# Hybrid layer on one core: 256 tokens mixed ahead of the expert retrieval, 768 inside it

## What was changed

A copy of w_in and w_out is written to DRAM as 28 pieces of 128 columns (0.52 MB each), and the first gather waits for it. The prompt is mixed in four passes of 256 tokens. Pass 0 takes place ahead of the retrieval with the resident weights. Passes 1 to 3 are cut into 36 steps each, six steps to a round, and run in rounds 0 to 17 of the retrieval, each piece of the weights being loaded from the copy into a ring of two tiles. The eight V tiles take the place of w_out; the U ring has six tiles instead of eight. The mixing works feature-major up to x1, and one pair of PSUM banks serves it. The normalised h2 is no longer stored for the prompt: x1 is read back, scaled by VectorE, transposed, and scaled and shifted by ScalarE; the rows for the dots come from eight transposes back into PSUM in place of a copy by ScalarE. Mixing units of each engine are placed between quads on TensorE and after dots k = 2, 15, 18, 22, 26 and 30 on VectorE.

```diff
+PASS = 2 * P
+PASSES = SEQ // PASS
+CHUNKS_IN = IN_DIM // P
+ORDER = ([("v", 0), ("v", 1), ("c", 0), ("h", 0), ("b", 0), ("v", 2), ("v", 3), ("u", 0), ("u", 1),
+          ("c", 1), ("h", 1), ("b", 1), ("u", 2), ("u", 3), ("c", 2), ("h", 2), ("b", 2), ("c", 3), ("h", 3), ("b", 3)]
+         + [("o", d) for d in range(KD)])
+FIRST_COL = {"b": 0, "c": CONV, "h": 2 * CONV, "u": 3 * CONV, "v": 4 * CONV, "o": 0}
...
+        "w": nc.dram_tensor("w_pieces", (len(ORDER), P, KD, P), F32, kind="Internal").ap(),
...
+        v_all = ctx.enter_context(nc.sbuf_tensor("v_all", [P, KD * D], F32))
+        w_out = v_all[:, :].rearrange("p (k n) -> p k n", k=KD)
+        wsT = ctx.enter_context(nc.sbuf_tensor("wsT", [P, G, P], F32))
+        condition(nc, t, scratch, ident, w_in, w_out, wsT, keysT, h2_in)
+        mix_and_peer(nc, t, scratch, ident, w_in, w_out, wsT, w_q, spare, v_all, keysT, h2_in)
...
-        peer(nc, t, scratch, ident, w_q, spare, keysT, h2_in, h2_landed)
...
+    URING = 6
...
+    STEPS = 36
+    PIECES = len(ORDER)
+
+    AT = {("x", 0): 1, ("x", 1): 3, ("v", 0): 4, ("v", 1): 5, ("c", 0): 6, ("h", 0): 7, ("b", 0): 8, ("m", 0): 9,
+          ("v", 2): 9, ("v", 3): 10, ("u", 0): 11, ("u", 1): 12, ("c", 1): 13, ("h", 1): 14, ("b", 1): 15, ("m", 1): 16,
+          ("u", 2): 16, ("u", 3): 17, ("c", 2): 18, ("h", 2): 19, ("b", 2): 20, ("c", 3): 21, ("h", 3): 22, ("b", 3): 23,
+          ("o", 0): 24, ("o", 1): 25, ("o", 2): 26, ("o", 3): 27, ("o", 4): 28, ("o", 5): 29, ("o", 6): 30, ("o", 7): 31,
+          ("r", 0): 32, ("r", 1): 34}
+
+    def units_at(s):
+        return [unit for unit, at in AT.items() if at == s]
+
+    def step_at(n, i):
+
+        if 0 <= n < 6 * (PASSES - 1) and i >= 2:
+            return n // 6 + 1, n % 6 * 6 + i - 2
+        return None
+
...
+        w_ring = [sb(f"w_ring{i}", [P, KD, P]) for i in range(2)]
...
+        u_rows = spare + [sb(f"u_rows{s}", [P, D]) for s in range(len(spare), URING)]
+        v_rows = [v_all[:, s * D:(s + 1) * D] for s in range(RING)]
...
+            def load_piece(n):
+                sp.dma_start(w_ring[n % 2][:, :, :], scratch["w"][n % PIECES]).then_inc(w_landed[n % 2], 16)
...
+                    store_x1(p, 1)
+                for kind, i in units_at(s):
+                    if (kind, i) in ORDER:
+                        ahead = (p - 1) * PIECES + ORDER.index((kind, i)) + 2
+                        done, each = done_of[kind]
+                        if ahead < (PASSES - 1) * PIECES:
+                            sp.wait_ge(done, each * p + i + 1)
+                            load_piece(ahead)
...
+            for n, (kind, i) in enumerate(ORDER):
+                col = FIRST_COL[kind] + i * P
+                src, stored = (w_out, wout_stored) if kind == "o" else (w_in, win_stored)
+                sp.dma_start(scratch["w"][n], src[:, :, col:col + P]).then_inc(stored, 16)
+            sp.wait_ge(b_done, CB)
+            sp.wait_ge(win_stored, 16 * CHUNKS_IN)
+            sp.dma_start(w_q[:, :, :], t["w_q"][0].rearrange("(k p) n -> p k n", p=P)).then_inc(wq_landed, 16)
+            load_piece(0)
+            load_piece(1)
+            store_x1(0, 0)
+            store_x1(0, 1)
+            sp.wait_ge(x1_stored, 32)
+            sp.wait_ge(x1std_done, 2)
             load_x1(0)
-            sp.dma_start(h2_s[:, :], scratch["h2"][NB * P:(NB + 1) * P, :]).then_inc(hs_landed, 16)
-            for b in range(NB):
...
+                elif g >= URING:
+                    pool.wait_ge(dots_done, g - URING + 1)
+                pool.indirect_dma_start(u_rows[g % URING][:, :], None, t["expert_u"][0],
+                                        bass.IndirectOffsetOnAxis(ap=idx, axis=0)).then_inc(u_landed[g % URING], 16)
...
                     if n < ROUNDS:
                         if n == 0 and i == 0:
+                            pool.wait_ge(win_stored, 16 * CHUNKS_IN)
+                            pool.wait_ge(wout_stored, 16 * KD)
                             pool.wait_ge(u_half_ready, n + 1)
...
+            dve.wait_ge(const_done, CONSTS)
+            for s in range(STEPS):
+                if s == 0:
+                    x_norm(0, 0)
+                    x_norm(0, 1)
+                    dve.wait_ge(mods_landed, 16 * 6)
+                elif s != 2:
...
+                        at = step_at(n - 1, QUADS - 1)
+                        if at:
+                            mix(*at)
...
+                    if k in (15, 18, 22, 26, 30):
+                        at = step_at(n, 2 + (15, 18, 22, 26, 30).index(k))
+                        if at:
+                            mix(*at)
...
+            def weights(p, kind, i, k):
+
+                if p == 0:
+                    col = FIRST_COL[kind] + i * P
+                    return (w_out if kind == "o" else w_in)[:, k, col:col + P]
+                return w_ring[ORDER.index((kind, i)) % 2][:, k, :]
+
+            def piece_landed(p, kind, i):
+                if p:
+                    n = (p - 1) * PIECES + ORDER.index((kind, i))
+                    pe.wait_ge(w_landed[n % 2], 16 * (n // 2) + 16)
+
+            def project(p, kind, i, rhs):
+                piece_landed(p, kind, i)
+                for k in range(KD):
+                    last = pe.matmul(place(kind, i), weights(p, kind, i, k), rhs[:, k, :], start=(k == 0), stop=(k == KD - 1))
+                return last
+
+            def square_sums(p, d):
...
+            def rows_back(blk):
+
+                pe.wait_ge(h2T_done, 4 * blk + 4)
+                if blk:
+                    pe.wait_ge(dots_done, WIDE * 4 * blk)
+                for k in range(KD):
+                    last = pe.transpose(ps_x[:, k * P:(k + 1) * P], h2T_of(blk)[:, k, :], ident[:, :])
+                last.then_inc(x_kept, 1)
...
+            for s in range(STEPS):
+                mix(0, s)
...
+                    at = step_at(n, i)
+                    if at:
+                        mix(*at)
...
```

More of the change, by code:

```diff
@@ L980, in heads_of, with begun_in @@
             return range(min(first, HEADS * (NB + 1)), min(first + (2 if n < 20 else 3), HEADS * (NB + 1)))
+        def begun_in(n):
+            return next((hd // HEADS for hd in heads_of(n) if hd % HEADS == 0 and 0 <= n < ROUNDS), None)
         def v_place(g):
@@ L989, in v_place @@
                 return v_rows[j % RING], v_landed[j % RING], LAST // RING + j // (2 * RING) + 1
-            return u_rows[j % RING], u_landed[j % RING], (WIDE * ROUNDS + NS) // RING + j // (2 * RING) + 1
+            m, before = j % RING, (WIDE * ROUNDS + NS) // URING
+            return tail_rows[m], tail_landed[m], (before if m >= 2 else 0) + j // (2 * RING) + 1
+        w_landed = [sem(f"w_landed{i}") for i in range(2)]
+        win_stored = sem("win_stored")
+        wout_stored = sem("wout_stored")
@@ new lines, in mix_and_peer @@
+        wq_landed = sem("wq_landed")
+        feature_landed = sem("feature_landed")
+        mods_landed = sem("mods_landed")
+        x_landed = [sem(f"x_landed{i}") for i in range(2)]
+        xr_landed = [sem(f"xr_landed{i}") for i in range(2)]
+        act_own = sem("act_own")
+        mix_step = sem("mix_step")
+        xstd_done = sem("xstd_done")
+        x_normed = sem("x_normed")
+        xT_done = sem("xT_done")
+        hT_done = sem("hT_done")
+        v_done = sem("v_done")
+        v_dev_done = sem("v_dev_done")
@@ new lines, in mix_and_peer @@
+        vstd_done = sem("vstd_done")
+        v_normed = sem("v_normed")
+        mixed_done = sem("mixed_done")
+        mixed_kept = sem("mixed_kept")
+        c_done = sem("c_done")
+        c_copied = sem("c_copied")
+        h_done = sem("h_done")
+        z_done = sem("z_done")
+        b_done = sem("b_done")
+        conv_done = sem("conv_done")
+        u_done = sem("u_done")
+        gated_done = sem("gated_done")
+        o_done = sem("o_done")
+        o_kept = sem("o_kept")
+        ossq_done = sem("ossq_done")
@@ L992, in peer @@
+        ostd_done = sem("ostd_done")
+        r_done = sem("r_done")
+        x1_done = sem("x1_done")
+        x1std_done = sem("x1std_done")
+        x1_stored = sem("x1_stored")
+        h2_ready = sem("h2_ready")
+        state_stored = sem("state_stored")
         gains_landed = sem("p_gains_landed")
-        hs_landed = sem("hs_landed")
+        late_landed = sem("late_landed")
+        h2_landed = sem("h2_landed")
         x1_landed = sem("x1_landed")
         xs_landed = sem("xs_landed")
-        u_landed = [sem(f"u_landed{s}") for s in range(RING)]
+        u_landed = [sem(f"u_landed{s}") for s in range(URING)]
@@ new lines, in _ @@
+            load_x(0, 0, x_tile(0, 0), x_landed)
+            with nc.allow_non_contiguous_dma("feature-major vectors"):
+                for dst, n in ((scale1_f, SCALE1), (shift1_f, SHIFT1)):
+                    sp.dma_start(dst, mod[NS, n, :].rearrange("(k p) -> p k", p=P)).then_inc(feature_landed, 16)
+            load_x(0, 1, x_tile(0, 1), x_landed)
```

(246 more changed lines are left out.)

660 lines of the change are left out of this document (223 added, 437 removed).

## What the kernel has to compute

```python
h = rms_norm(x) * (1 + sc1) + sh1
b, c, hc, u, v = split(h @ w_in)                  # w_in 1024 x 2560, five groups of 512 columns
yc = b * conv3(c * hc)                            # causal, depthwise, width 3
ys = u * (tril(w_s[g]) @ group_norm(v) + b_s[g])  # inside chunks of 128 tokens, 4 groups
x1 = x + gt1 * rms_norm(concat(yc, ys) @ w_out)   # w_out 1024 x 1024
h2 = rms_norm(x1) * (1 + sc2) + sh2
# for each token and each of 8 heads: 16 of 16384 experts by product keys
q = h2 @ w_q; s = q . sub_keys; expert, g = top16(s)
act = gelu(expert_u[expert] . h2)                 # 128 rows of 4 KB a token
out = x1 + gt2 * rms_norm(sum(g * act * expert_v[expert]))   # 128 more rows a token
```

## Baseline

| what | value |
|---|---|
| median of three runs | 3348.87 us |
| span of the profiled execution | 3345.5 us |
| first normalisation of the prompt starts | 135.7 us |
| first instruction of the retrieval | 588.9 us |
| busy: TensorE, VectorE, GpSimd | 1762.1, 1988.0, 1963.9 us |
| moved | 1169.76 MB, mean 350 GB/s |
| moved by the gathers (q0) | 1092.49 MB |

### Its profile

The page is one execution under the profiler, slowest core; times in us unless marked ns, Lnnn a source line. Parts: engine busy times, 40 slices in busy tenths (PEclk is TensorE's granted clock), DMA queues, the critical chain, the costliest instruction groups (busy, mean ns, idle before and its releaser), DMA issues.

```text
span 3345.5 us, 24905 instructions
## 1 busy us (share of the span) xinstructions
PE 1762.1 (53%) x7584; PEld 699.0 (21%) x7594; DVE 1988.0 (59%) x5159; ACT 370.2 (11%) x948; POOL 1963.9 (59%) x2097
## 2 busy tenths in 40 slices
PE   5599998344444443444444444445554555554335
PEld 2244443211111111111111111112221222221001
DVE  0221412866666666666666666667777777777542
ACT  0202101100101010101010101010111111111001
POOL 0000000477777776777677777776777677776775
PEclk7799999666766666666666676676776776676556
DMA  9500204699999999999999999999999999999998
GB/s 366 216 0 32 76 0 157 240 409 409 407 407 406 407 405 404 406 405 407 407 407 403 403 403 409 407 406 398 409 406 405 406 404 399 409 406 387 408 409 337
DMA packets 327627, 1169.76 MB, mean 350 GB/s; under 512 B 38869, under 2 KB 45797, under 8 KB 325446
## 3 DMA queue, kind: packets, MB, share of 16 engines
q0 software_dynamic: 298832, 1092.49, 82.5%
q1 hardware_dynamic: 22230, 71.76, 5.8%
q10 hardware_dynamic: 6432, 3.90, 0.4%
HBM read 1154.54 MB, written 13.48 MB: 349 GB/s over the span
## 4 chain that ended last, share of the span: by engine, by line
DMA 34%; DVE 18%; POOL 16%; issue 8%; PE 6%; ACT 0%; POOLq 0%; DVEq 0%; ACTq 0%
DMA v_rows<-in_expert_v_dram,v_idx 14%; DMA wide<-in_expert_u_dram,u_idx 11%; DMA u_rows<-in_expert_u_dram,u_idx 9%; POOL v_rows L1104 8%; PE ps_y L1503 5%; POOL wide L1092 5%; DVE u_rows L1369 4%; DVE wide L1369 3%; POOL u_rows L1092 3%; DVE pick L1322 1%; DVE pick L1328 1%; DVE pick_f L1333 1%; DVE top_i L1287 1%; DVE top_i L1294 1%; DVE s_less L1285 1%
## 5 line engine op out<-in xcount | busy, mean ns | idle before, releaser
L1503 PE MATMUL ps_y<-v_rows,spread 128*32 128x512 f32 x4032 | 844.5, 982 | 1317.5 <-DMA v_rows<-in_expert_v_dram,v_idx 1317.1
L1104 POOL DMA_INDIRECT v_rows<-in_expert_v_dram,v_idx x1008 | 953.6, 946 | 423.7 <-issue 266.8
L1369 DVE CUSTOM_DVE_ANT_0 wide<-wide,ps_x 128x1024 f32<-128x1024 f32 x512 | 616.8, 1219 | 410.2 <-DMA wide<-in_expert_u_dram,u_idx 394.0
L1369 DVE CUSTOM_DVE_ANT_0 u_rows<-u_rows,ps_x 128x1024 f32<-128x1024 f32 x512 | 614.4, 1219 | 374.8 <-DMA u_rows<-in_expert_u_dram,u_idx 372.2
L1092 POOL DMA_INDIRECT wide<-in_expert_u_dram,u_idx x512 | 486.6, 950 | 182.0 <-issue 110.2
L1092 POOL DMA_INDIRECT u_rows<-in_expert_u_dram,u_idx x512 | 482.4, 942 | 164.6 <-issue 89.4
L1503 PEld LDWEIGHTS ps_y<-v_rows,spread 128*32 128x32 f32 x4032 | 164.9, 151 | 1870.0 <-issue 1860.7
L1446 PE MATMUL ps_a<-wide,h2T 128*128 128x256 f32 x1152 | 283.1, 401 | 7.6 <-ACT h2T L1141 6.5
L1446 PEld LDWEIGHTS ps_a<-wide,h2T 128*128 128x128 f32 x1152 | 224.7, 201 | 119.3 <-issue 80.6
L624 POOL DMA_DIRECT2D wide<-in_w_q_dram x1 | 0.9, 892 | 387.7 <-PE mix_pair L794 387.7
L794 PE MATMUL mix_pair<-hT,wide 128*128 128x512 f32 x512 | 220.8, 593 | 0.0
(11 more groups left out here) (237 smaller groups left out, 1595.3 us busy)
## 6 DMA issues: line engine op xcount, KB each, us to landing
ada_w<-in_w_ada_dram SPq DMA_DIRECT2D x12, 2048.0 KB, 15.3
v_rows<-in_expert_v_dram,v_idx POOLq DMA_INDIRECT x1008, 8.9
wide<-in_w_in_dram SPq DMA_DIRECT2D x8, 1280.0 KB, 24.3
x_in<-in_x_prompt_dram SPq DMA_DIRECT2D x16, 512.0 KB, 3.9
wide<-in_w_q_dram POOLq DMA_DIRECT2D x1, 8192.0 KB, 26.0
wide<-in_expert_u_dram,u_idx POOLq DMA_INDIRECT x512, 8.9
u_rows<-in_expert_u_dram,u_idx POOLq DMA_INDIRECT x512, 8.9
w_out<-in_w_out_dram SPq DMA_DIRECT2D x1, 4096.0 KB, 39.1
```

The source lines that it names most:

```text
L1104: pool.indirect_dma_start(home[:, :], None, t["expert_v"][0], bass.IndirectOffsetOnAxis(ap=idx, axis=0)).then_inc(landed, 16)
L1369: dve.tensor_tensor_reduce(rows[:, :], rows[:, :], x, 1.0, 0.0, ALU.mult, ALU.add, acc).then_inc(done, 1)
L1503: last = pe.matmul(ps_y[32 * j:32 * j + 32, c * HALF:(c + 1) * HALF], spread[n % 2][:, 32 * m:32 * m + 32], homes[j][0][:, c * HALF:(c + 1 ...
```

## Measured

New time over old: 0.953, so faster.

The changed kernel takes 3191.1 us (median of four runs, 3189.19 to 3193.75), where the kernel before took 3348.89 us beside it. The ratio is 0.953, with a 95% interval of 0.9517 to 0.9544, so 157.8 us are gained. 3200 us were predicted.

What follows compares the result with a forecast made beforehand. The prediction took the retrieval to be bound by its transfers at 401 GB/s. From 3349 us it took 309 for the earlier start and added 133 for bytes and 30 for the shorter ring: about 3200 us, range 3130 to 3290.

Steps and rivals of the forecast that it cites:

- the retrieval is bound by its transfers: Old kernel after gathers begin: transfers bind it, 2727 us at 401 GB/s, DMA share 1.01, while VectorE, TensorE and GpSimd are less busy.
- The gain ahead of the retrieval: Before the gathers: leaving a quarter of the mixing there lets gathers begin near 310 us instead of about 619, 309 us gained.
- Pass 0: Mixing left ahead of the retrieval: about 105 us of TensorE, with normalisation and short waits lasting from 136 to about 275 us.
- Query weights, first search and index: Between the mixing ahead and the first gathers: said to need the same 30 us as in the old kernel.
- the copy of the weights to DRAM: Before the first gather: 14.7 MB in runs of 512 bytes, expected to finish just beside the pass, at worst 40 us late.
- the 310 us that the prediction went by: Predicted time at which gathers begin in the changed kernel, against about 619 us in the old one.
- the start of the gathers: Beginning of the retrieval: put at about 619 us in the old kernel and near 310 us in the changed one.
- The bytes inside: Inside the retrieval: 44.0 MB of weight pieces and 9.4 MB of x and x1 at 401 GB/s add 133 us.
- the mixing fits in the idle time of VectorE and TensorE: Inside the retrieval: three quarters of the mixing add some 86 us to VectorE and 310 us or more to TensorE, within idle time.
- the 30 us added for a U ring of six tiles: Inside the retrieval: six U tiles instead of eight cover 8 us VectorE searches less, with mixing steps between them; 30 us added.
- The way to the other side: In-order engines wait at mixing steps, the U ring drains, each of 32 rounds grows 6 us: about 3380 us; slower has chance 0.05.
- the sum of 3203 us: Whole kernel: 3349 - 309 + 133 + 30, given in the prediction as about 3200 us.

## Looking back

### Why the prediction was right, and which term was filled wrongly

The main cause of the measured outcome: in the kernel before, the mixing of 768 of 1024 tokens stood ahead of a retrieval that is bound by its transfers, on engines that had idle time in it. Moved inside, it costs its bytes and nearly nothing else. The first dot starts 324.7 us earlier (294.3 instead of 618.9 us), the retrieval grows by 166.6 us (2726.6 to 2893.2 us), and the kernel goes from 3348.9 to 3191.1 us.

- That the retrieval is bound by its transfers was right. It moved 401 GB/s before and 397 GB/s after, at a DMA share of 1.01 both times, while TensorE had 370 us and VectorE 70 us more work in it. A run without all mixing inside was 30.4 us shorter in the retrieval than one that left out only the piece loads; 26.5 us of that are the bytes of x and x1 and of two pieces, so the steps on the engines cost about 4 us.
- The gain ahead of the retrieval was put at 309 us and measured 324.7 us. Pass 0, the 256 tokens mixed ahead, was taken to end at 275 us and ended at 267 us, 8 us earlier. Query weights, first search and index were put at 30 us and took 27, 3 us less. That the copy of the weights to DRAM would end just beside the pass, at worst 40 us late, was too cautious: its runs of 512 bytes went at 291 GB/s and it was through at about 200 us. The remaining 5 us are the difference between 275 + 30 = 305 us and the 310 us that the prediction went by. What it called the start of the gathers is the first dot in both kernels; the first gather is issued 7 to 8 us ahead of it, and moved by 323.9 us.
- The bytes inside, 44.0 MB of weight pieces and 9.4 MB of x and x1, were priced at 133 us. With 43.0 MB of piece loads left out the retrieval was 106.2 us shorter, which is 405 GB/s; with the rest of the mixing left out as well, another 30.4 us. Together 136.6 us.
- That the mixing fits in the idle time of VectorE and TensorE was right in kind and roughly in size: 86 us and 310 us or more were said, 70 us and 370 us measured. One reason for TensorE's 370 us: the 1152 matmul instructions of its projections inside the retrieval were busy for 300 us, where at the rate of pass 0 (256 of them in 55.8 us) they would have taken 251 us. One took 379 ns in pass 0, mostly at a granted clock of 1.00 (2.4 GHz), and 410 to 422 ns on average inside the retrieval, where the clock was 0.73 on average, between its levels of 1.2 and 2.4 GHz.
- That the 30 us added for a U ring of six tiles came out was luck: they were the right sum of the wrong parts. The ring cut to six in the kernel before costs 15.5 us, half of what was said. The other part was not seen ahead: the four stores of the convolution state, 4 KB in words of 4 bytes, now run in round 18 amid the gathers instead of in the mixing, where the DMA share was 0.14 on average. They take the stream from 410 to 221 GB/s for 40 us; with them left out, the kernel took 3170.5 us, 20.6 us less. The change moves these stores and the prediction did not ask what they meet at their new place.
- The way to the other side, in-order engines that wait for each other at the mixing steps, so that the U ring drains and each of 32 rounds takes 6 us more, did not come about. From 800 to 1200 us, amid the mixing, the changed kernel moved 406 GB/s. Its price was also not added up well: 6 us for each of 32 rounds are 192 us, which makes 3365 us in place of the 30 us and 3395 us beside them, where about 3380 us was said.

So the terms missed by little: the start was 16 us better than said and the retrieval 4 us worse, which makes 12 us less than the sum of 3203 us that was rounded to 3200.

What stays open: the cost of the shorter ring was measured in the kernel before alone, and no changed kernel with eight U tiles was run; so that it costs some 15 us there too, and in which rounds, is not shown. Nor is it shown why the state stores cost 18.4 us of stream in the changed kernel, 15.3 us without the piece loads and 13.0 us with no mixing inside.

### What to carry to other kernels

When one stage is bound by transfers and another by an engine, put them on top of each other and price the move in bytes: what the engines do in their idle time was almost free here (about 4 us for 314 us of TensorE work), and 53 MB of extra traffic cost 137 us. With the two stages overlapped, go through every small transfer that the move shifts along with it; one made of single words can be hidden where transfers idle and cost as much as 7.5 MB where they are the bound. The Trainium skill, "DMA: Bandwidth & Descriptors", section "Issuing engines are not separate DMA queues", says that transfers issued from different engines share the same 16 engines and interleave; the piece loads issued by SyncE beside GpSimd's gathers bear that out, 43.0 MB for 106.2 us.

### What the runs showed of the hardware

- Four stores with 1024 single words of 4 bytes brought the core's transfers down to 221 GB/s for 40 us, which is 18.4 us of stream, while the DMA share was 0.98 over these 40 us and never under 0.89 in 10 us. In the kernel before, in the mixing, they landed 8.6 us after their issue (median); in the changed kernel, amid the gathers, 27.9 us after.
- Copies from SBUF to DRAM whose SBUF side has runs of 512 bytes went at 291 GB/s, at a DMA share of 1.02; with the gathers of rows of 4 KB the core moved 402 to 410 GB/s in most slices of the retrieval, at a share of 1.01 to 1.03.
- A U ring of six tiles, with one U gather every 2.7 us, lost only 15.5 us against a ring of eight over 32 rounds, although searches of 8 us stop its reader 72 times. A V gather landed 8.9 us after its issue with eight U tiles and 8.2 us with six (medians).
